# A hybrid encoder layer on eight cores: the first slot in ranges of contraction steps, and the norm weight folded into the split of x

## The chip, the cores and the metric

The kernel runs on the 8 cores of one Trainium2 chip. Each core computes 256 of the 2048 tokens from its own copy of the inputs and doesn't wait for the others. The time is that of the slowest core, in device microseconds.

## The reference

One layer, batch 1, 2048 tokens, width 1024, in float32: RMSNorm, one input projection whose columns feed a bidirectional gated linear recurrence (HGRN2, 4 heads of 128) and a bidirectional attention group (8 query heads, 2 key/value heads of 64, rotary positions), one output projection, residual, RMSNorm, SwiGLU, residual, RMSNorm. Cut to what the change touches:

```
h = _rmsnorm(x, norm1_w[l])              # y = x * rsqrt(mean(x*x) + EPS) * norm1_w
u = jnp.einsum('bld,de->ble', h, w_in[l])
u_q, u_ff, u_fb, u_i, u_g, a_q, a_k, a_v = jnp.split(u, splits, axis=-1)
f = lb + (1.0 - lb) * jax.nn.sigmoid(zf)  # decay, from u_ff and u_fb
k = (1.0 - lb) * jax.nn.sigmoid(-zf)      # keys of the recurrence; its values are u_i
```

## The kernel before, in words

Each core needs the recurrence states that reach its own 256 tokens from the rest, and all keys and values of the attention. So `project_and_recur` goes through eight **slots** of 256 tokens: 0 to 6 are the other cores' tokens (`SLOTS` = 7), of which it computes gates, values and attention keys/values; slot 7 is its own, with all columns. The order of work is written out by hand, engine by engine, with semaphores between.

Products are in float32 precision by three matmuls: both operands are split into a rounded part (`hi`, on ScalarE) and a remainder (`lo`, a subtraction), and PE adds hi\*hi, hi\*lo and lo\*hi for each of the `KD` = 8 contraction steps of 128 (`split_products`, L73). x comes transposed (`xT`, 128 x 8 x 256). It is multiplied by the norm weight in place (`scaled_by_gain`, L333): by POOL for each slot (`scale_x`, L442), for slot 0's first half by VectorE. ScalarE then rounds it (`round_x`, L549, two copies of 128x1024) and VectorE subtracts (`split_x`, L727). The factor rsqrt(...) is applied later, to the products (a row of it is made on PE from diagonals, `invert` and `spread_rstd`).

Weights come in chunks of 512 KB (128x1024) through a ring of four raw buffers (`RING`): SP loads chunk i once the remainder of chunk i - 4 is done, ScalarE rounds it (`round_chunk`), VectorE or POOL makes the remainder. The ten startup chunks are 0 and 1 (first half of the gate columns, k = 0 to 3 and 4 to 7), 2 and 3 (second half), 4 to 7 (values, two steps each), 8 and 9 (attention k/v). Of their remainders POOL makes 2, 5 and 8 (`by_dve`, L277). Half 2 of the gate columns, not needed before slot 4, is loaded in slot 0 (`next_half`, L296).

Slot j on PE: gate products for two pairs of heads (`gates`, L980; 96 matmuls of 256 columns), the row of rstd, turning the split attention keys of slot j - 1 (L1002), values (48 matmuls of 512 columns), k/v (48 of 256), turning and adding the recurrence's keys of slot j - 1. In slot 0 the first gate columns run in two halves of the contraction; the value and k/v products wait for all their weights. On ScalarE slot j is: sigmoids of the first pair, turned keys, `round_x(j + 1)`, sigmoids of the second pair, logarithms, (a half of weights), exponential, statistics of the next x, roots, values. On VectorE: row, gate inputs, `split_x(j + 1)`, keys, running sum, k/v, states, `invert(j + 1)` (the diagonals, L705), then `prepare_keys(j)` (the key chain from L771 to the split keys, L788). On POOL: scaling of x(j + 1), remainders, weighted keys, split of the values. Every projection matmul is recorded under lines 80 to 82, every DVE remainder under 692, POOL's under 436.

Before its first product PE makes `WARM_UP` = 48 transposes (L1062).

Of the kernel before, what the change touches and what calls it, by code (L numbers as in the profile page):

```python
# [137 lines left out]
def project_and_recur(nc, block, sem, const, mem, lb, one_less, q_prep, x_slots, xT_slots, norm1_w, w_halves, w_i, w_kv,  # L138
# [20 lines left out]
    WARM_UP = 48  # L159
# [62 lines left out]
    scaled_first, xT_first = sem("xT_first_half_scaled"), sem("xT_first_half_here")  # L222
    scaled, hi_ready, lo_ready = sem("xT_scaled"), sem("hT_hi_ready"), sem("hT_lo_ready")
# [125 lines left out]
    def _(sp):  # L349
# [156 lines left out]
    def _(act):  # L506
# [39 lines left out]
        def round_x_half(j, half):  # L546
            nc.scalar.activation(hT[j % 2][0][:, k_half(half), :], xT[:, k_half(half), :], ACT.Copy).then_inc(hi_ready, 1)
# [1645 lines left out]
```

## Time and profile before

| | us |
|---|---|
| runs shown | 706.92 and 707.50, median 707.21 |
| profiled execution | 706.76 |
| its span, core 1 (slowest) | 705.1 |
| spans of the other cores | 701.1 to 703.9 |
| PE busy (span of core 1) | 653.7 (93%) |
| DVE, ACT, POOL busy | 404.2 (57%), 387.7 (55%), 272.0 (39%) |
| DMA moved | 90.87 MB, mean 129 GB/s |

The rows further down are from core 1. A row of the timeline has the start in us, the duration in us, the engine, the line of the kernel, the operation, what it writes and reads, the shapes and a count; in brackets how long its engine stood idle before it and what ended that. PE is TensorE (matmuls are pipelined, so that the busy times of neighbours overlap), ACT ScalarE, DVE VectorE, POOL GpSimd, SPq the queue of DMA issues.

### The profile page before, as it was taken

How to read it: one execution, taken by the hardware profiler on the slowest of the kernel's cores; microseconds unless marked ns; L12 is line 12 of the kernel's file. 1: busy time of each engine (PE TensorE's matmuls, PEld its weight loads, DVE VectorE, ACT ScalarE, POOL GpSimd, SP SyncE). 2: the span in 40 equal slices, each digit the busy share in tenths (PEclk: the TensorE clock that was granted, in tenths of full speed). 3: DMA queues.
4: the chain of work that ended last, by engine and by line, in shares of the span. 5: the costliest groups of instructions: out<-in, count | busy, mean ns of one | idle time of the engine just before them, and what ended most of it. 6: DMA issues, size and time to landing. Idle time of an engine off the chain costs nothing.

```text
span 705.1 us, 11332 instructions; the slowest of 8 cores (701.1 to 705.1 us)
## 1 busy us (share of the span) xinstructions
PE 653.7 (93%) x4564; PEld 599.4 (85%) x4564; DVE 404.2 (57%) x617; ACT 387.7 (55%) x557; POOL 272.0 (39%) x152
## 2 busy tenths in 40 slices
PE   5987999999999999889976999979999999999994
PEld 5877899998989898889964778878799999999993
DVE  2657546456666651998738778854653333333334
ACT  3574727385747555598246777765553334334432
POOL 2245123063728162511135103204545555555550
PEclk9998999999999999999998999999999999999998
DMA  8872314062635414442620100106466666666621
GB/s 210 241 222 76 94 61 152 17 235 62 219 85 204 136 49 109 135 135 78 230 97 2 58 1 10 52 1 183 175 184 181 201 186 193 190 185 188 188 69 60
DMA packets 28866, 90.87 MB, mean 129 GB/s; under 512 B 6032, under 2 KB 8208, under 8 KB 27536
## 3 DMA queue, kind: packets, MB, share of 16 engines
q1 hardware_dynamic: 28816, 90.16, 42.0%
q8 instruction: 36, 0.59, 0.4%
q14 instruction: 14, 0.11, 0.1%
HBM read 84.91 MB, written 5.24 MB: 128 GB/s over the span
## 4 chain that ended last, share of the span: by engine, by line
PE 54%; DVE 8%; ACT 4%; issue 2%; DMA 2%; POOL 1%; SPq 0%; DVEq 0%; ACTq 0%
PE ps_gu L80 6%; PE ps_gu L82 6%; PE ps_gu L81 6%; PE ps_pv L1416 4%; PE ps_t L1402 3%; PE ps_y L2052 3%; PE ps_y L2053 3%; PE ps_y L2054 3%; PE ps_s L1391 2%; DMA w_raw<-in_w_halves 2%; PE ps_s L1392 2%; PE ps_value L80 2%; PE ps_value L82 2%; PE ps_value L81 2%; PE ps_gate L80 2%
## 5 line engine op out<-in xcount | busy, mean ns | idle before, releaser
L1874 POOL TENSOR_TENSOR gu_lo<-w_chunk,gu_hi 128x1024 fp32r<-128x1024 f32 x44 | 107.6, 2465 | 81.9 <-ACT gu_hi L1885 81.9
L80 PE MATMUL ps_gate<-hT_hi,w_half_hi 128*128 128x256 f32 x320 | 91.8, 287 | 11.7 <-DVE w_half_lo L692 6.3
L80 PE MATMUL ps_gu<-hT_hi,gu_hi 128*128 128x256 f32 x352 | 99.0, 281 | 0.4 <-POOL gu_lo L1874 0.4
L82 PE MATMUL ps_gu<-hT_hi,gu_lo 128*128 128x256 f32 x352 | 98.8, 281 | 0.0
L81 PE MATMUL ps_gu<-hT_lo,gu_hi 128*128 128x256 f32 x352 | 98.8, 281 | 0.0
L81 PE MATMUL ps_gate<-hT_lo,w_half_hi 128*128 128x256 f32 x320 | 91.3, 285 | 0.0
L82 PE MATMUL ps_gate<-hT_hi,w_half_lo 128*128 128x256 f32 x320 | 91.3, 285 | 0.0
L436 POOL TENSOR_TENSOR w_half_lo<-w_raw,w_half_hi 128x1024 fp32r<-128x1024 f32 x21 | 51.8, 2486 | 89.8 <-ACT w_half_hi L519 89.8
L80 PEld LDWEIGHTS ps_gate<-hT_hi,w_half_hi 128*128 128x128 f32 x320 | 62.3, 195 | 12.8 <-issue 12.5
L81 PEld LDWEIGHTS ps_gu<-hT_lo,gu_hi 128*128 128x128 f32 x352 | 67.4, 191 | 0.7
L80 PEld LDWEIGHTS ps_gu<-hT_hi,gu_hi 128*128 128x128 f32 x352 | 66.1, 188 | 1.8 <-issue 1.0
L82 PEld LDWEIGHTS ps_gu<-hT_hi,gu_lo 128*128 128x128 f32 x352 | 66.1, 188 | 0.0
L81 PEld LDWEIGHTS ps_gate<-hT_lo,w_half_hi 128*128 128x128 f32 x320 | 62.2, 194 | 0.3
L82 PEld LDWEIGHTS ps_gate<-hT_hi,w_half_lo 128*128 128x128 f32 x320 | 62.3, 195 | 0.0
L1564 ACT ACTIVATE probs_hi<-ps_t 128x512 fp32r<-128x512 f32 x64 | 38.1, 600 | 30.7 <-PE ps_t L1402 30.0
L519 ACT ACTIVATE w_half_hi<-w_raw 128x1024 fp32r<-128x1024 f32 x36 | 37.2, 1056 | 31.9 <-DMA w_raw<-in_w_halves 31.2
L1994 DVE TENSOR_TENSOR gate_up_inputs<-ps_gu,x_rstd_row 128x512 f32<-128x512 f32 x22 | 15.2, 692 | 68.7 <-PE ps_gu L82 68.7
L1665 DVE TENSOR_TENSOR probs_lo<-ps_t,probs_hi 128x512 fp32r<-128x512 f32 x64 | 43.0, 685 | 19.2 <-ACT probs_hi L1564 19.2
L80 PE MATMUL ps_value<-w_i_hi,hT_hi 128*128 128x512 f32 x128 | 52.6, 411 | 0.0
L1921 ACT ACTIVATE silu<-gate_up_inputs 128x256 f32<-128x256 f32 x22 | 9.3, 422 | 76.3 <-DVE gate_up_inputs L1994 76.3
L81 PE MATMUL ps_value<-w_i_lo,hT_hi 128*128 128x512 f32 x128 | 51.2, 400 | 0.0
L82 PE MATMUL ps_value<-w_i_hi,hT_lo 128*128 128x512 f32 x128 | 51.2, 400 | 0.0
(267 smaller groups left out, 1764.9 us busy)
## 6 DMA issues: line engine op xcount, KB each, us to landing
w_chunk<-in_w_gate_up SPq DMA_DIRECT2D x44, 512.0 KB, 4.6
w_raw<-in_w_halves SPq DMA_DIRECT2D x36, 512.0 KB, 8.4
w_chunk<-in_w_down SPq DMA_DIRECT2D x22, 512.0 KB, 3.7
x_row<-in_x_slots SPq DMA_DIRECT2D x16, 512.0 KB, 4.2
xT<-in_xT_slots SPq DMA_DIRECT2D x7, 1024.0 KB, 8.9
w_out_raw<-in_w_out SPq DMA_DIRECT2D x8, 512.0 KB, 5.2
w_raw<-in_w_i SPq DMA_DIRECT2D x4, 512.0 KB, 5.0
v_split_scratch<-v_stage SPq DMA_DIRECT2D x8, 256.0 KB, 3.0
```

The lines of the kernel that those rows point to most:

```text
L80: nc.tensor.matmul(out, s_hi(k), m_hi(k), start=(k == 0), stop=False)
L81: nc.tensor.matmul(out, s_hi(k), m_lo(k), start=False, stop=False)
L82: last = nc.tensor.matmul(out, s_lo(k), m_hi(k), start=False, stop=(k == steps - 1))
L436: nc.gpsimd.tensor_sub(lo, raw_part(i, steps), f32(hi)).then_inc(lo_pool, 1)
L519: nc.scalar.activation(hi, raw_part(i, steps), ACT.Copy).then_inc(chunk_hi, 1)
L1402: ins = nc.tensor.transpose(ps_t[j % 2][:, c * P:(c + 1) * P], probs[U % PROBS][:, (4 * j + c) * P:(4 * j + c + 1) * P], const["ident"][:, :])
L1416: ins = nc.tensor.matmul(ps_o[:, cols], v_split[:, c, 2 * j // GROUP, :], split[j % 2][:, c, :, :].rearrange("p h q -> p (h q)"), start=(c ...
L1564: nc.scalar.activation(probs_hi[u // 2 % 2][:, 4 * j:4 * j + 4, u % 2, :], ps_t[j % 2][:, :].rearrange("p (c q) -> p c q", q=P), ACT.Copy) ...
L1665: nc.vector.tensor_sub(lo, ps_t[j % 2][:, :].rearrange("p (c q) -> p c q", q=P), f32(hi)).then_inc(lo_ready, 1)
L1874: nc.gpsimd.tensor_sub(lo, raw[i % RING][:, :], f32(hi)).then_inc(lo_pool, 1)
L2052: nc.tensor.matmul(bank, act_hi[s][:, toks], d_hi[s][:, cols], start=first, stop=False)
L2053: nc.tensor.matmul(bank, act_hi[s][:, toks], d_lo[s][:, cols], start=False, stop=False)
```

## The change

The first slot's data come in four ranges of contraction steps (`X_PARTS`: 0-1, 2-3, 4-5, 6-7). SP loads weights and x of the first two ranges in transfers of 256 KB, in turn; chunk 1 and the second half of x follow whole. The norm weight is loaded by ScalarE's queue. ScalarE rounds x times the weight, one step (128x256) at a time with a per-partition scale; VectorE makes the remainder from the unscaled x with one scalar_tensor_tensor per step (x times weight minus the rounded part). POOL's and VectorE's multiplications go, in all slots. PE starts each range of the first gate columns (both halves of the columns) when it is there, and runs second gate columns, values and k/v of slot 0 chunk by chunk. All ten startup remainders are VectorE's. In slot 0 ScalarE rounds x of slot 1 ahead of the sigmoids. Half 2 is loaded, rounded and split in slot 1 instead of slot 0. The warm-up has 40 transposes and waits for one constant less.

```diff
-    WARM_UP = 48
+    WARM_UP = 40
...
-        return i < STARTUP and i % 3 != 2 or chunks[i][0] == "half" and chunks[i][1] // 2 in (S_Q, S_AQ, S_G)
+        return i < STARTUP or chunks[i][0] == "half" and chunks[i][1] // 2 in (S_Q, S_AQ, S_G)
...
-        return [half_of(j, pair) + BUFFERS] if j >= SAME_SIDE - 1 else [2] if (j, pair) == (0, 0) else []
+        return [half_of(j, pair) + BUFFERS] if j >= SAME_SIDE - 1 else [2] if (j, pair) == (1, 0) else []
...
+    X_PARTS = [range(0, 2), range(2, 4), range(4, 6), range(6, KD)]
+    def x_split(j, half=1):
+        return len(X_PARTS) + 2 * (j - 1) + half + 1
...
-        sp.dma_start(gain[:, :], norm1_w).then_inc(rows_here, 16)
-        for half, here in enumerate((xT_first, xT_here)):
-            sp.dma_start(xT[:, k_half(half), :], xT_slots[0, :, k_half(half), :]).then_inc(here, 16)
-            load_chunk(half)
+        src, _, _, steps = chunk_parts(0)
+        for part, here in enumerate((w_first, chunk_here[0])):
+            sp.dma_start(cut(raw_part(0, steps), X_PARTS[part]), cut(src, X_PARTS[part])).then_inc(here, 16)
+            sp.dma_start(cut(xT, X_PARTS[part]), cut(xT_slots[0], X_PARTS[part])).then_inc(xT_first[part], 16)
+        load_chunk(1)
+        sp.dma_start(xT[:, k_half(1), :], xT_slots[0, :, k_half(1), :]).then_inc(xT_here, 16)
...
-        pool.wait_ge(rows_here, 16)
-        pool.wait_ge(xT_here, 16)
-        scaled_by_gain(nc.gpsimd, k_half(1)).then_inc(scaled, 1)
-        for i in range(STARTUP):
-            if not by_dve(i):
-                remainder(i)
         for j in range(SLOTS):
-            scale_x(j + 1)
...
+        def round_x_part(j, ks):
+            for k in ks:
+                last = nc.scalar.activation(hT[j % 2][0][:, k, :], xT[:, k, :], ACT.Copy, scale=gain_of(k))
+            last.then_inc(hi_ready, 1)
         def round_x(j):
-            act.wait_ge(scaled, j + 1)
+            act.wait_ge(xT_here, 16 * (j + 1))
             wait_for(act, v_done, OT * (j - 1))
             for half in range(2):
-                round_x_half(j, half)
+                round_x_part(j, range(KD)[k_half(half)])
...
+        nc.scalar.dma_start(gain[:, :], norm1_w).then_inc(rows_here, 16)
+        act.wait_ge(const_ready, 1)
...
+        for part, (w_part, x_part) in enumerate(((w_first, xT_first[0]), (chunk_here[0], xT_first[1]))):
+            act.wait_ge(w_part, 16)
+            last = nc.scalar.activation(cut(w_hi, X_PARTS[part]), cut(raw_part(0, steps), X_PARTS[part]), ACT.Copy)
+            if part == 1:
+                last.then_inc(chunk_hi, 1)
+            act.wait_ge(rows_here, 16)
+            act.wait_ge(x_part, 16)
+            round_x_part(0, X_PARTS[part])
+        round_chunk(1)
+        act.wait_ge(xT_here, 16)
+        for ks in X_PARTS[2:]:
+            round_x_part(0, ks)
+        for i in range(2, 6):
             round_chunk(i)
...
         for j in range(SLOTS):
+            if j == 0:
+                round_x(j + 1)
             sigmoids(j, 0)
             if j > 0:
                 take_turned_keys(j - 1)
-            round_x(j + 1)
+                round_x(j + 1)
...
+        def split_x_part(j, ks, ready):
+            dve.wait_ge(hi_ready, ready)
+            for k in ks:
+                last = nc.vector.scalar_tensor_tensor(out=hT[j % 2][1][:, k, :], in0=xT[:, k, :], scalar=gain_of(k),
+                                                      in1=f32(hT[j % 2][0][:, k, :]), op0=ALU.mult, op1=ALU.subtract)
+            last.then_inc(lo_ready, 1)
...
             if (j, pair) == (0, 0):
+                for part, ks in enumerate(X_PARTS):
+                    pe.wait_ge(lo_ready, part + 1)
+                    wait_remainders(pe, min(part, 2))
+                    first_products(ps_g[0], ks, half_weights)
+                return
+            elif j == 0:
                 for part in range(2):
-                    pe.wait_ge(lo_ready, part + 1)
-                    wait_remainders(pe, part + 1)
+                    wait_remainders(pe, 3 + part)
+                    first_products(ps_g[1], range(KD)[k_half(part)], half_weights, 1)
+                return
...
+        def rest_of_first_slot():
+            first, steps = first_chunk["i", 0], CHUNK_K
+            first_tokens(lambda t: (ps_v[t][:, :], True), [(first + c, range(c * steps, (c + 1) * steps)) for c in range(KD // steps)],
+                         weights(wi_hi, wi_lo, slice(0, HGW)), v_done)
+            spread_rstd(0)
+            first, steps = first_chunk["kv", 0], 2 * CHUNK_K
+            first_tokens(kv_part, [(first + c, range(c * steps, (c + 1) * steps)) for c in range(KD // steps)],
+                         weights(wkv_hi, wkv_lo, slice(0, KVW)), kv_done)
...
-        pe.wait_ge(const_ready, 4)
+        pe.wait_ge(const_ready, 3)
```

`first_products` and `first_tokens` issue the same three matmuls per step as `split_products`; the first goes over both column halves for the given steps, the second waits for the remainder of each chunk and then goes over both token tiles for its steps.

## Rows read from the trace of the kernel before

**Rows 1.** Timeline of PE, core 1 (start us, us, line, operation, tiles, count, wait before)
```profile
13.55 0.35 PE L80 MATMUL ps_gate<-hT_hi,w_half_hi 128*128 128x256 f32 x1 [2.74 <-DVE w_half_lo L692]
...
18.79 0.55 PE L80 MATMUL ps_gate<-hT_hi,w_half_hi 128*128 128x256 f32 x1 [3.59 <-DVE w_half_lo L692]
...
46.52 0.40 PE L80 MATMUL ps_value<-w_i_hi,hT_hi 128*128 128x512 f32 x1
...
52.13 0.28 PE L80 MATMUL ps_gate<-hT_hi,w_half_hi 128*128 128x256 f32 x1
...
64.80 0.71 PE L977 MATMUL ps_turn<-rstd_diagonal,scan_ones 128*128 128x128 f32 x4 [1.10 <-DVE rstd_diagonal L705]
68.06 1.12 PE L1002 MATMUL ps_kv<-ident,k_split 128*128 128x128 f32 x4 [2.55 <-DVE k_split L788]
...
102.33 0.60 PE L1002 MATMUL ps_kv<-ident,k_split 128*128 128x128 f32 x4
```

**Rows 2.** PE's waits, 100 to 290 us: us in total, times, longest
```profile
PE ps_kv L1002 <- DVE k_split L788: 2.4, 3, 1.2
```

**Rows 3.** Stretches: busy PE, PEld, DVE, ACT, POOL, granted clock, DMA share, GB/s
```profile
20.00:25.00 5.00, 5.00 (x36) 5.00 (x36) 4.60 (x6) 1.23 (x3) 2.10 (x2) 0.80 0.83 250
...
70.00:75.00 5.00, 5.00 (x17) 3.95 (x16) 2.36 (x2) 4.95 (x7) 0.00 (x0) 0.68 0.23 67
```

**Rows 4.** Timeline of SP's queue at the start
```profile
1.72 0.42 SPq L354 DMA_DIRECT2D w_raw<-in_w_halves  x1
...
2.65 4.97 SPq L354 DMA_DIRECT2D w_raw<-in_w_halves  x3
```

**Rows 5.** DMA issues at 1.72 and 2.65: KB, us from issue to landing
```profile
w_raw<-in_w_halves SPq DMA_DIRECT2D x1, 512.0 KB, 9.3
...
w_raw<-in_w_halves SPq DMA_DIRECT2D x1, 512.0 KB, 11.0
```

**Rows 6.** Groups by line and shape, 0 to 340: busy, mean ns, idle before
```profile
L547 ACT ACTIVATE hT_hi<-xT 128x1024 fp32r<-128x1024 f32 x16 | 16.1, 1051 | 10.7 <-DVE xT L335 6.6 <-POOL xT L335 4.1
L569 ACT ACTIVATE log_decay<-sig_p,lb,one_less_lb 128x256 f32<-128x256 f32 x28 | 14.6, 594 | 0.1
...
L794 DVE SCALAR_TENSOR_TENSOR edge_states<-ps_state,slot_flags,edge_states 128x512 f32<-128x512 f32 x14 | 9.8, 743 | 0.0
```

**Rows 7.** Stretches again: DMA share and GB/s are the last two columns
```profile
17.00:19.50 2.50, 0.71 (x3) 0.75 (x4) 2.02 (x3) 2.50 (x4) 1.28 (x1) 0.81 0.03 11
...
24.00:38.65 14.65, 12.50 (x82) 11.21 (x81) 7.92 (x10) 9.20 (x11) 4.54 (x2) 1.00 0.98 304
```

**Rows 8.** Timeline of POOL, DVE and ACT, slots 0 and 1
```profile
38.76 3.96 POOL L335 TENSOR_TENSOR xT<-xT,norm_gain 128x2048 f32<-128x2048 f32 x1 [0.58 <-DMA xT<-in_xT_slots]
...
49.38 6.78 DVE L743 TENSOR_TENSOR_SCAN log_decay<-scan_ones,log_decay 128x257 f32<-128x257 f32 x4 [3.17 <-ACT log_decay L569]
...
50.38 5.23 POOL L436 TENSOR_TENSOR w_half_lo<-w_raw,w_half_hi 128x1024 fp32r<-128x1024 f32 x2 [7.66 <-ACT w_half_hi L519]
...
56.20 1.06 ACT L575 ACTIVATE sig_p<-log_decay 128x1024 f32<-128x1024 f32 x1 [3.65 <-DVE log_decay L743]
...
60.86 3.60 POOL L335 TENSOR_TENSOR xT<-xT,norm_gain 128x2048 f32<-128x2048 f32 x1
...
61.18 3.56 DVE L705 TENSOR_SCALAR rstd_diagonal<-ident,x_rstd 128x128 f32<-128x128 f32 x2
...
72.73 0.62 ACT L559 ACTIVATE sig_p<-sig_n 128x512 f32<-128x512 f32 x1
...
77.44 1.28 ACT L575 ACT_TABLE_LOAD   x1
...
81.20 2.44 DVE L743 TENSOR_TENSOR_SCAN log_decay<-scan_ones,log_decay 128x257 f32<-128x257 f32 x4
```

**Rows 9.** Timeline of DVE, the key chain of slots 1 and 3
```profile
92.93 0.43 DVE L778 TENSOR_TENSOR k_squares_then_scaled<-k_squares_then_scaled,k_norm_row 128x256 f32<-128x256 f32 x1
...
160.73 3.71 DVE L778 TENSOR_TENSOR k_squares_then_scaled<-k_squares_then_scaled,k_norm_row 128x256 f32<-128x256 f32 x1
```

More of the change, by code:

```diff
@@ L221, in project_and_recur @@
     row_done, row_ready = sem("rstd_row_done"), sem("rstd_row_ready")
-    scaled_first, xT_first = sem("xT_first_half_scaled"), sem("xT_first_half_here")
-    scaled, hi_ready, lo_ready = sem("xT_scaled"), sem("hT_hi_ready"), sem("hT_lo_ready")
+    xT_first, w_first = [sem(f"xT_first_columns_here{part}") for part in range(2)], sem("w_first_columns_here")
+    hi_ready, lo_ready = sem("hT_hi_ready"), sem("hT_lo_ready")
     z_ready = sem("gate_inputs_ready")
@@ L331, in k_half, with gain_of, cut @@
         return slice(half * KD // 2, (half + 1) * KD // 2)
-    def scaled_by_gain(eng, ks):
-        return eng.tensor_mul(xT[:, ks, :], xT[:, ks, :], gain[:, ks].unsqueeze(2).to_broadcast([P, ks.stop - ks.start, OWN]))
+    X_PARTS = [range(0, 2), range(2, 4), range(4, 6), range(6, KD)]
+    def x_split(j, half=1):
+        return len(X_PARTS) + 2 * (j - 1) + half + 1
+    def gain_of(k):
+        return gain[:, k:k + 1]
+    def cut(ap, ks):
+        return ap[:, ks.start:ks.stop, :]
     def full_keys(eng, d):
@@ L800, in startup_remainders @@
                     remainder(i)
+        _, w_hi, w_lo, steps = chunk_parts(0)
         dve.wait_ge(rows_here, 16)
-        dve.wait_ge(xT_first, 16)
-        scaled_by_gain(nc.vector, k_half(0)).then_inc(scaled_first, 1)
-        for half in range(2):
-            split_x_half(0, half)
-            startup_remainders([half])
+        dve.wait_ge(hi_ready, 1)
+        nc.vector.tensor_sub(cut(w_lo, X_PARTS[0]), cut(raw_part(0, steps), X_PARTS[0]), f32(cut(w_hi, X_PARTS[0])))
+        split_x_part(0, X_PARTS[0], 1)
+        dve.wait_ge(chunk_hi, 1)
+        nc.vector.tensor_sub(cut(w_lo, X_PARTS[1]), cut(raw_part(0, steps), X_PARTS[1]), f32(cut(w_hi, X_PARTS[1]))).then_inc(lo_dve, 1)
+        split_x_part(0, X_PARTS[1], 2)
+        startup_remainders([1])
+        for part in range(2, 4):
+            split_x_part(0, X_PARTS[part], part + 1)
         startup_remainders(range(2, 4))
@@ L978, in spread_rstd, with first_products, first_tokens @@
             last.then_inc(row_done, 1)
+        def first_products(bank, ks, stationary, n=0):
+            for half in range(2):
+                s_hi, s_lo = stationary(n, slice(half * P, (half + 1) * P))
+                m_hi, m_lo = tokens(0)
+                out = bank[:, half * OWN:(half + 1) * OWN]
+                for k in ks:
+                    nc.tensor.matmul(out, s_hi(k), m_hi(k), start=(k == half == 0), stop=False)
+                    nc.tensor.matmul(out, s_hi(k), m_lo(k), start=False, stop=False)
+                    last = nc.tensor.matmul(out, s_lo(k), m_hi(k), start=False, stop=(k == KD - 1 and half == 1))
+                if ks[-1] == KD - 1:
+                    last.then_inc(gated, 1)
+        def first_tokens(banks, chunk_list, moving, ready):
+            for c, ks in chunk_list:
+                wait_remainders(pe, c + 1)
+                for t in range(OT):
+                    (s_hi, s_lo), (m_hi, m_lo) = tokens(0, t), moving
+                    out, alone = banks(t)
+                    for k in ks:
+                        nc.tensor.matmul(out, s_hi(k), m_hi(k), start=(k == 0 and (alone or t == 0)), stop=False)
+                        nc.tensor.matmul(out, s_hi(k), m_lo(k), start=False, stop=False)
+                        last = nc.tensor.matmul(out, s_lo(k), m_hi(k), start=False, stop=(k == KD - 1 and (alone or t == OT - 1)))
+                    if ks[-1] == KD - 1 and (alone or t == OT - 1):
+                        last.then_inc(ready, 1)
         def gates(j, pair):
@@ L983, in gates @@
             if (j, pair) == (0, 0):
[L985 to L992 removed]
+                for part, ks in enumerate(X_PARTS):
[4 more added lines that the diff above has]
+            elif j == 0:
+                for part in range(2):
+                    wait_remainders(pe, 3 + part)
+                    first_products(ps_g[1], range(KD)[k_half(part)], half_weights, 1)
+                return
+            elif set_of(j) != set_of(j - 1):
                 wait_weights(pe, "half", half_of(j, pair))
```

50 lines of the change are left out of this document (13 added, 37 removed).

## The prediction

> **What bounds the kernel now.** I read the spans of all cores first: core 1 is the slowest, 705.1 us of the profiled execution's 706.76, so 1.66 us lie around the span; that execution is 0.45 us under the median of 707.21. The page's busy times then say that PE is busy in 93% of the span, so a gain must come from where PE waits or runs at the low clock. The timeline of PE shows where that is [rows 1]. PE's first product starts at 13.55 us after a wait of 2.74. At 15.20 it stops for 3.59, until the second half of x and of the first weights is there (18.79), and it stops once more ahead of the k/v products. At the end of slot 1's gates it waits 1.10 for the diagonals (until 64.80) and 2.55 for slot 0's split keys (until 68.06). Between those places it is full: the 24 value products from 46.52 to 52.13 take 5.61 us (0.234 each), the 96 gate products from 52.13 to 63.70 take 11.57 (0.1205 each). From 100 to 290 us it has only three waits for split keys, 2.4 us together [rows 2]. Two stretches run partly at the lower clock level (1.2 of 2.4 GHz) after the long waits: granted 0.80 in 20 to 25 us, 0.68 in 70 to 75 us [rows 3]. What the change can give is how much earlier the turn of slot 0's keys (68.06) comes, plus those 2.4 us. From the turn on the cores share nothing and PE works through, so all of it is carried to the end.
>
> **The start in ranges.** I assume that transfers go one after the other at the same rate whatever their cut. Today the second 512 KB lands at 1.72 + 9.3 = 11.0 us and the fourth at 2.65 + 11.0 = 13.65 [rows 4, 5]. In the new order the four transfers of 256 KB are the first 1 MB, so range 1 is complete at about 11.0; chunk 1 is third, and k = 4 to 7 of x is fourth, at 13.65. SP's three issues from 2.65 on took 4.97 us [rows 4], so it was held up by what it had queued; with two more transfers it is held longer, but chunks 2 and 3, which come behind, wait for 2 MB ahead of them anyway.
>
> ScalarE rounds x in pieces of 128x256 with the gain as scale. No row shows such a copy. It lies between a quarter of the 128x1024 copy, 1051/4 = 263 ns, and the 128x256 logarithm with two per-partition operands, 594 [rows 6]; I take 0.41 us per piece in a row and 0.5 for one alone, nearer the logarithm, whose shape it has. VectorE's new piece (scalar_tensor_tensor, 128x256) costs at most the 743 ns of one of twice its width [rows 6], and by its 256 columns no less than half of that, 372; I take 0.40. So range 2 is rounded at 13.7 + 0.9 = 14.6, split at 15.5, and PE starts it at 15.6; range 3 is split at 16.4, before PE needs it. Ranges 0 and 1 (24 products) are done between 10.6 and 14.5. From 15.6 PE has 24 + 48 gate products (8.6), 48 value products (11.2), 48 k/v products (5.8) and 0.3 for the row of rstd, to 41.5; then 96 gate products of slot 1 (11.5): **53.0** instead of 63.70.
>
> Today POOL does three of the ten startup remainders; VectorE now does all, at some 1.2 us each. They are due at 17.7, 18.8 (second gates' weights), 20.6 to 26.0 (values), 32.6 and 33.8 (k/v); PE asks for them at 18.5, 21.3, from 24.2 to 32.6, at 35.7 and 38.5. The least slack is 0.8 us; beyond it a late remainder would delay PE by as much. The shorter warm-up ends near 8.5 us and nobody waits for it. The gain's transfer has ScalarE's queue to itself.
>
> **x of slot 1.** The weight ring decides the next loads: chunk 5 may be loaded once chunk 1 is split (14.7), chunks 6 and 7 at 17.7 and 18.8. Today DMA is idle from 17.0 to 19.5 for this (share 0.03), and from 24 to 38.65 it moves 304 GB/s at a share of 0.98 [rows 7]. Chunk 5 now fills the time to 18.3, the rest begins near 19.7. Until x of slot 1 is in, two value chunks, x rows, k/v weights and x itself are to come, 4.2 MB, with up to 0.6 MB of slot 1's x rows among them: at 304 GB/s 13.8 to 15.7 us. x lands at X = 33.5 to 35.4; I take 34.8. Today POOL starts on it at 38.76, released by its landing [rows 8].
>
> Here the Trainium skill speaks against the change: "DMA: Bandwidth & Descriptors", section "Measured (HBM→SBUF, 128 partitions, SWDGE, issued from GpSimd)", asks for transfers of 1 MiB or more, as each has a fixed cost of some 2.0 us. Were that paid one after the other, four pieces would land, by an estimate from the page's fit, over 3 us later than two. The trace doesn't bear it out for queued transfers: two more of 512 KB landed within 2.6 us of the second [rows 4, 5].
>
> **Slot 0 to the turn.** ScalarE now rounds x of slot 1 ahead of the sigmoids: eight pieces, 3.4 us from X. Behind it in its queue stand the sigmoids, whose inputs are ready at 36.9, so they wait 1.3 us for it. Then come a table load, 1.28, and two pairs of sigmoids and the logarithms: in slot 1 the second pair, a load and the logarithms take 72.73 to 77.44, 4.7, and the first pair 1.3. The running sum takes 6.78 today, with POOL subtracting two chunks beside it, and 2.44 in slot 1, where POOL rests [rows 8]. The load, rounding and remainder of half 2 move to slot 1 (on SP behind the store of slot 0's keys), so slot 0 pays 2.44. From the exponential (56.20) to the turn (68.06) it is 11.86 today; of it the two diagonals, 3.56, started just after POOL's scaling of x [rows 8], lose some 3.1 to that scaling, which goes. So the turn is at X + 3.4 + 1.3 + 6.0 + 0.1 + 2.5 + 8.8 = X + 22.1 = **56.9**, 11.2 us earlier. This chain is now last, and not PE, ready since 53.0. VectorE's split of x (eight pieces beside ScalarE's) ends near 40.6, ahead of PE's 41.5.
>
> **Slots 1 to 7.** Rounding x goes from 2.0 to 3.4 us in each slot, 1.4 more on the chain to the split keys. Against it POOL's scaling goes: a 128x256 multiplication of the key chain took 3.71 us beside it for slot 3's keys and 0.43 without it for slot 1's [rows 9]. The chain gets 3.3 - 1.4 = 1.9 shorter, and the three waits, 1.2 the longest [rows 2], go. With pieces of 0.594 the 1.4 becomes 2.7 and some tenths stay. Half 2's remainder now lengthens slot 1's running sum by 4.3, but slot 1's keys are split 2.6 us after 92.93 [rows 9], at 95.5, and PE turns them at 102.33 [rows 1]: 6.8 us of cover.
>
> **Sum.** 11.2 + 2.4 = 13.6 us. For the clock after the turn I take nothing, since PE still waits some 4 us there; 1.6 either way is possible (0.68 in 5 us). 706.76 - 13.6 = 693.2, from the median **693.6**.
>
> **Rivals.** (a) *The clock falls in the first slot.* PE now gets four short bursts with waits of about 2.1, 1.0 and 1.1 us. For it: the wait of 3.59 after a burst of 1.65 was followed by the low level [rows 1, 3]; against: the one of 2.74 was not. If all 72 gate products from 15.6 on ran at half clock, PE would end 8.6 later, at 61.6, and be last: turn at 62.0, total 698.7. The Trainium skill has this in "TensorE: Matmul & The Clock Gate", section "HAM oscillation — how this bites in real kernels", which advises to "do all K-tiles for one M-tile before DMA-waiting", the opposite of what is done here. (b) *The transfers are the limit.* If smaller pieces, or eight cores loading at once, cost what earlier issues gain, x of slot 1 lands at 38.65 as today: turn at 60.8, 7.3 + 2.4 gained, 697.5. For it: a DMA share of 0.98 already; against: the idle 2.5 us are filled. (c) *The chain is shorter* and PE's 53.0 the bound: turn at 53.4 and no fall of the clock: 14.7 + 2.4 + 1.6 gained, 688.5. It needs x near 31 us. (d) *A scaled piece costs as much as a whole tile*, 1.06 us, 8.5 per slot: the turn moves back by 5.1, and in the three slots whose keys are late already the chain is 6.5 - 3.3 = 3.2 longer, so that 9.6 us are added there where 2.4 were to go: 11.2 - 5.1 - 9.6 = -3.5, or **711**, slower than before. It decides from 0.95 us per piece on. Against it stands the 594 of the nearest row.
>
> **Numbers.** Forecast 0.55 (own range 690.5 to 696.5, from X between 33 and 36.5, the pieces' bounds and the clock), (a) 0.12, (b) 0.16, (c) 0.13, (d) 0.04. A difference of 2%, 14.1 us, is about what a measurement of this kernel can tell from no change; it lies at 693.1, inside the forecast's range. Faster by over 2%: 0.24 of the forecast's 0.55, (c), and 0.04 of (a) and (b), where they come in part: 0.41. Slower by over 2% needs (d) beyond its price: 0.02. Within 2%: 0.57. The range reaches to (c) below and past (a) and (b) above, 688 to 700.
>
> **What would show it.** After: PE's first gate product at 10 to 11 us, the last wait of the first slot ending near 15.6 and none ahead of the k/v products, slot 1's gates ending near 53, the turn near 57 behind split keys, a scaled copy near 0.5 us, the key chain's multiplication at 0.43 in every slot, no wait for the split keys of slots 3 to 5. The forecast is wrong if the turn lies outside 55 to 59, if PE waits for x of slot 1 ahead of its gates, or if later slots get new waits for split keys.

## The result, and the profile after

The changed kernel took 695.06 us (median) against 706.92 of the kernel before on the same chips: ratio 0.9834, 95% interval 0.9816 to 0.9851, so 11.9 us or 1.7% less. (Medians here and below hold every execution; ratios leave out those that a disturbed die made longer.) Its profiled execution took 695.62, with a span of 693.7 on core 3, the slowest.

**The place that the prediction speaks of**, first as the timeline of PE, core 3, against [rows 1]:

```profile
9.54 0.38 PE L1006 MATMUL ps_gate<-hT_hi,w_half_hi 128*128 128x256 f32 x1 [0.53 <-DVE hT_lo L737]
12.21 0.38 PE L1006 MATMUL ps_gate<-hT_hi,w_half_hi 128*128 128x256 f32 x1 [0.99 <-DVE hT_lo L737]
16.34 0.38 PE L1006 MATMUL ps_gate<-hT_hi,w_half_hi 128*128 128x256 f32 x1 [2.50 <-DVE hT_lo L737]
...
55.02 0.28 PE L82 MATMUL ps_gate<-hT_hi,w_half_lo 128*128 128x256 f32 x1
...
56.13 0.71 PE L996 MATMUL ps_turn<-rstd_diagonal,scan_ones 128*128 128x128 f32 x4 [0.83 <-DVE rstd_diagonal L716]
59.44 1.11 PE L1051 MATMUL ps_kv<-ident,k_split 128*128 128x128 f32 x4 [2.60 <-DVE k_split L802]
```

The first gate product comes at 9.54 instead of 13.55, the last wait of the first slot ends at 16.34 instead of 18.79, slot 1's gates end at 55.30 instead of 63.70, and the turn of slot 0's keys comes at 59.44 instead of 68.06. The wait of 2.60 for the split keys is still there, as long as before: both sides of it moved.

PE's waits from 100 to 290 us, against [rows 2], have lost those for split keys; one for keys of the core's own slot is left, which the kernel before has behind 290 us:

```profile
PE ps_gate L80 <- DVE r_neg_k L725: 3.6, 1, 3.6
```

The chain to the turn, as the timeline of ScalarE and VectorE:

```profile
37.57 3.32 ACT L546 ACTIVATE hT_hi<-xT,norm_gain 128x256 fp32r<-128x256 f32 x8 [1.72 <-DMA xT<-in_xT_slots]
38.92 1.29 DVE L725 TENSOR_TENSOR sig_n<-ps_gate,rstd_row 128x512 f32<-128x512 f32 x2
...
40.91 1.28 ACT L559 ACT_TABLE_LOAD   x1
...
46.01 2.09 ACT L569 ACTIVATE log_decay<-sig_p,lb,one_less_lb 128x256 f32<-128x256 f32 x4
...
48.13 2.44 DVE L757 TENSOR_TENSOR_SCAN log_decay<-scan_ones,log_decay 128x257 f32<-128x257 f32 x4 [4.75 <-ACT log_decay L569]
...
50.61 1.06 ACT L575 ACTIVATE sig_p<-log_decay 128x1024 f32<-128x1024 f32 x1 [1.21 <-DVE log_decay L757]
...
55.60 0.48 DVE L716 TENSOR_SCALAR rstd_diagonal<-ident,x_rstd 128x128 f32<-128x128 f32 x2
...
58.96 0.43 DVE L802 TENSOR_TENSOR k_split<-k_rotated,k_split 128x256 fp32r<-128x256 f32 x1
```

x of slot 1 lands at 37.57, and from there the chain follows almost without a gap: eight roundings in 3.32 us, a table load, sigmoids and logarithms, a running sum of 2.44 (before 6.78), diagonals of 0.48 for two (before 3.56 [rows 8]). The groups by line and shape, 0 to 340 us, give the new pieces' price, single ones among them (against [rows 6]):

```profile
L546 ACT ACTIVATE hT_hi<-xT,norm_gain 128x256 fp32r<-128x256 f32 x64 | 26.7, 500 | 6.0 <-DMA xT<-in_xT_slots 6.0
L737 DVE SCALAR_TENSOR_TENSOR hT_lo<-xT,norm_gain,hT_hi 128x256 fp32r<-128x256 f32 x64 | 26.4, 481 | 18.3 <-ACT hT_hi L546 18.3
```

Why x lands only then is in the stretches (the last two columns are DMA share and GB/s, the one before them the granted clock), against [rows 3, 7]:

```profile
17.00:19.50 2.50, 2.50 (x16) 2.50 (x15) 2.44 (x4) 2.16 (x3) 0.00 (x0) 0.62 0.83 244
19.50:24.00 4.50, 4.50 (x34) 4.50 (x33) 3.83 (x11) 2.25 (x3) 0.00 (x0) 0.83 0.77 204
24.00:37.57 13.57, 13.57 (x71) 11.39 (x70) 5.06 (x8) 6.85 (x10) 0.00 (x0) 1.00 0.98 304
...
15.00:20.00 5.00, 3.66 (x22) 3.66 (x23) 4.90 (x11) 4.44 (x7) 0.00 (x0) 0.76 0.81 250
20.00:25.00 5.00, 5.00 (x40) 5.00 (x40) 4.18 (x7) 1.98 (x3) 0.00 (x0) 0.90 0.84 227
60.00:65.00 5.00, 5.00 (x14) 3.99 (x13) 2.15 (x5) 4.43 (x10) 0.00 (x0) 0.50 0.22 65
65.00:70.00 5.00, 5.00 (x29) 4.33 (x28) 2.22 (x6) 4.94 (x9) 0.00 (x0) 0.96 1.00 269
```

The hole in 17 to 19.5 is filled (share 0.83 against 0.03), but from 19.5 to 24 us DMA moves 204 GB/s at a share of 0.77, and the last stretch runs at the same 304 GB/s as before. SP issued the transfer of x at 23.09, against 26.65 before; it took 14.5 us to land, against 12.0. So of 3.6 us by which the issue moved, 2.4 were lost in the queue. Over the eight cores it is the same: the issue goes from 26.3 to 23.1 in the mean, and the time to the landing from 12.0 to 14.5. The last two rows show what the wait for the turn leaves behind: a granted clock of 0.50 for five microseconds.

**All eight cores.** One core is a small sample: x of slot 1 landed between 34.9 and 40.3 us before, by core. The table gives means over the eight cores of each kernel's profiled execution, read from the same rows on each core: X, the landing of x of slot 1 (start of the first instruction that waits for it); G, the start of the last gate product of slot 1; T, the turn; R, span less T. In three kernels ScalarE is busy when x lands, so that X can't be read (–); in e1 one core is left out for this. Times are best compared by the ratio, taken against the kernel before on the same chips: its median differs between the groups of runs (705.62 to 708.28), and beside e10 to e13 the executions that count for the ratio scatter most (705.66 to 715.69), so that these intervals are wide.

| kernel | X | G | T | T - X | R | median | ratio (95%) |
|---|---|---|---|---|---|---|---|
| before | 38.3 | 61.5 | 67.1 | 28.8 | 635.5 | 706.92 | 1 |
| the change | 37.6 | 54.7 | 59.4 | 21.8 | 631.5 | 695.06 | 0.9834 (0.9816–0.9851) |
| e1, POOL scales | 37.7 | 56.4 | 64.9 | 27.2 | 634.8 | 702.97 | 0.9940 (0.9920–0.9960) |
| e2, half 2 in slot 0 | 35.8 | 52.9 | 61.5 | 25.6 | 631.6 | 699.04 | 0.9875 (0.9845–0.9904) |
| e3, sigmoids first | – | 56.5 | 58.5 | – | 629.1 | 693.71 | 0.9809 (0.9791–0.9826) |
| e4, whole transfers | 35.3 | 52.3 | 57.1 | 21.8 | 631.1 | 694.63 | 0.9821 (0.9797–0.9845) |
| e5, POOL's remainders | 37.2 | 54.4 | 59.0 | 21.8 | 631.2 | 695.65 | 0.9847 (0.9819–0.9875) |
| e6, folding alone | – | 60.8 | 63.2 | – | 630.6 | 698.07 | 0.9894 (0.9866–0.9922) |
| e8, x behind rows | 39.1 | 55.9 | 60.9 | 21.8 | 631.4 | 698.39 | 0.9869 (0.9843–0.9894) |
| e9, key chain first | 37.0 | 53.6 | 54.1 | 17.2 | 630.9 | 689.60 | 0.9760 (0.9735–0.9785) |
| e10, folding and half 2 | – | 60.3 | 60.8 | – | 629.3 | 696.95 | 0.9821 (0.9773–0.9868) |
| e11, PE kept busy | 36.9 | 54.4 | 58.8 | 21.9 | 629.0 | 691.51 | 0.9758 (0.9712–0.9804) |
| e12, e10 and key chain first | 36.5 | 60.1 | 60.6 | 24.1 | 629.0 | 695.79 | 0.9819 (0.9773–0.9865) |
| e13, e9 and whole transfers | 35.6 | 53.0 | 53.5 | 17.9 | 630.7 | 687.64 | 0.9703 (0.9657–0.9749) |

From before to after the mean span falls by 11.6: 0.7 from X, 7.0 from T - X, 3.9 from R. R holds the waits for split keys that went (on the eight cores 1.4 to 3.9 us between 70 and 300 us, 2.7 in the mean). It also holds what the clock costs behind the turn. An estimate of that is 15 us times what the granted clock of the 15 us behind T lacks to 1.00: in the mean 2.4 us before and 2.0 after, 0.8 in e6, 0.2 in e3, and nothing in e9 to e13. Some 0.8 us of the 3.9 stay open.

### The profile page after: what moved, and what is told of

It reads as the page before. It is cut to its first block, busy times and chain, and to the rows that moved or that the text cites. A ratio compares the mean times of both kernels' runs of the same rounds, so it can differ in the third digit from the quotient of the medians.

```text
span 693.7 us, 11398 instructions; the slowest of 8 cores (686.8 to 693.7 us)
## 1 busy us (share of the span) xinstructions
PE 651.1 (94%) x4556; PEld 597.3 (86%) x4556; DVE 395.9 (57%) x668; ACT 397.4 (57%) x606; POOL 237.6 (34%) x141
## 4 chain that ended last, share of the span: by engine, by line
PE 78%; DVE 9%; ACT 5%; DMA 4%; issue 2%; POOL 1%; SPq 0%; DVEq 0%; ACTq 0%
PE ps_gu L80 6%; PE ps_gu L82 6%; PE ps_gu L81 6%; PE ps_value L80 4%; PE ps_value L81 4%; PE ps_value L82 4%; PE ps_gate L80 4%; PE ps_gate L82 4%; PE ps_gate L81 4%; DMA xT<-in_xT_slots 4%; PE ps_pv L1470 4%; PE ps_t L1456 3%; PE ps_y L2106 3%; PE ps_y L2107 3%; PE ps_y L2108 3%
## 5 line engine op out<-in xcount | busy, mean ns | idle before, releaser
L80 PE MATMUL ps_gate<-hT_hi,w_half_hi 128*128 128x256 f32 x288 | 81.9, 284 | 5.4 <-DVE r_neg_k L725 5.4
L445 POOL TENSOR_TENSOR w_half_lo<-w_raw,w_half_hi 128x1024 fp32r<-128x1024 f32 x20 | 50.3, 2534 | 99.2 <-ACT w_half_hi L516 99.2
L81 PE MATMUL ps_gate<-hT_lo,w_half_hi 128*128 128x256 f32 x288 | 81.6, 283 | 0.0
L82 PE MATMUL ps_gate<-hT_hi,w_half_lo 128*128 128x256 f32 x288 | 81.6, 283 | 0.0
L80 PEld LDWEIGHTS ps_gate<-hT_hi,w_half_hi 128*128 128x128 f32 x288 | 55.4, 192 | 6.1 <-issue 5.8
L81 PEld LDWEIGHTS ps_gate<-hT_lo,w_half_hi 128*128 128x128 f32 x288 | 55.5, 193 | 0.3
L82 PEld LDWEIGHTS ps_gate<-hT_hi,w_half_lo 128*128 128x128 f32 x288 | 55.5, 193 | 0.0
L1708 DVE TENSOR_REDUCE half_max<-ps_s 128x1 f32<-128x1024 f32 x32 | 39.0, 1222 | 17.0 <-PE ps_s L1446 16.3
L1456 PE MATMUL ps_t<-ident,probs 128*128 128x128 f32 x256 | 39.2, 286 | 9.3 <-DVE probs_lo L1719 9.3
L516 ACT ACTIVATE w_half_hi<-w_raw 128x1024 fp32r<-128x1024 f32 x35 | 35.8, 1052 | 18.7 <-DMA w_raw<-in_w_halves 18.3
L80 PE MATMUL ps_value<-w_i_hi,hT_hi 128*128 128x512 f32 x112 | 46.3, 414 | 0.0
```

What stands on the lines that cost most here:

```text
L80: nc.tensor.matmul(out, s_hi(k), m_hi(k), start=(k == 0), stop=False)
L81: nc.tensor.matmul(out, s_hi(k), m_lo(k), start=False, stop=False)
L82: last = nc.tensor.matmul(out, s_lo(k), m_hi(k), start=False, stop=(k == steps - 1))
L445: nc.gpsimd.tensor_sub(lo, raw_part(i, steps), f32(hi)).then_inc(lo_pool, 1)
L516: nc.scalar.activation(hi, raw_part(i, steps), ACT.Copy).then_inc(chunk_hi, 1)
L1456: ins = nc.tensor.transpose(ps_t[j % 2][:, c * P:(c + 1) * P], probs[U % PROBS][:, (4 * j + c) * P:(4 * j + c + 1) * P], const["ident"][:, :])
```

## The experiments

Each run is the changed kernel with one edit, where nothing else is said; the cuts of code leave out what only prepares the edit.

### Folding and half 2

**e1: POOL scales x of slots 1 to 7 again.**

```diff
+            pool.wait_ge(xT_here, 16 * (j + 2))
+            scaled_by_gain(nc.gpsimd, slice(0, KD)).then_inc(scaled, 1)
-                round_x_part(j, range(KD)[k_half(half)])
+                nc.scalar.activation(hT[j % 2][0][:, k_half(half), :], xT[:, k_half(half), :], ACT.Copy).then_inc(hi_ready, 1)
```

> The changed kernel, but with POOL multiplying x of slots 1 to 7 by the norm weight as before, ScalarE rounding it in two whole copies and VectorE subtracting (slot 0 stays as changed). Theory (the turn of slot 0's keys follows the landing of x of slot 1 by a chain of some 22 us, and POOL's scaling stands in that chain and delays VectorE beside it): the scaling adds 3.8 us and the copies save 1.3 in slot 0, the diagonals of slot 1 lose 3.1 beside the scaling of x of slot 2, and three waits for split keys of 2.4 us in all come back: 695.1 + 8.0 = 703 us. Rival (what the folding saves on POOL it costs again on ScalarE and VectorE, eight pieces for two): 694 to 697. Rival (PE's earlier start is what gained): no more than 2.4 slower, 697.5.

Measured: 702.97 us, ratio 0.994 (0.992 to 0.996). On core 5 the timeline of POOL, VectorE and PE shows the price ahead of the turn:

```profile
56.98 3.60 POOL L341 TENSOR_TENSOR xT<-xT,norm_gain 128x2048 f32<-128x2048 f32 x1
57.30 3.55 DVE L724 TENSOR_SCALAR rstd_diagonal<-ident,x_rstd 128x128 f32<-128x128 f32 x2
60.91 1.23 PE L1005 MATMUL ps_turn<-rstd_diagonal,scan_ones 128*128 128x128 f32 x4 [5.13 <-DVE rstd_diagonal L724]
```

Two diagonals that take 0.48 us in the changed kernel last as long as POOL's multiplication beside them. The waits for split keys of later slots are back too (three, 2.0 us in all on this core). Without the folding, two thirds of the gain are gone.

**e6: the folding alone**, on the kernel before.

```diff
-            scaled_by_gain(nc.gpsimd, slice(0, KD)).then_inc(scaled, 1)
+                last = nc.scalar.activation(hT[j % 2][0][:, k, :], xT[:, k, :], ACT.Copy, scale=gain_of(k))
```

> The kernel before with the folding alone: norm weight as scale of the rounding and of the remainder of x in all slots, POOL scales nothing; start, order, remainders and half 2 as before. Theory: x of slot 1 lands as before (about 38.7 us); slot 0's chain loses POOL's scaling of x ahead of the rounding and the two stalled diagonals (some 3 us), the running sum stays at 6.8 us beside POOL; the turn comes 3 to 6 us earlier than before, and the three waits for split keys (2.4 us) go: about 700, 698 to 702. Rival 1 (folding only removes the later waits): 704 to 705.5. Rival 2 (folding is the whole gain, order and ranges bring nothing): 694 to 696.

Measured: 698.07, ratio 0.9894 (0.9866 to 0.9922): 7.5 us of the 11.9, within the theory's range. The turn came 3.9 us earlier in the mean, and R is 4.9 lower, twice the theory's 2.4: the waits for split keys went (2.7), and the clock behind the turn costs some 1.6 less by the estimate above.

**e2: half 2 back in slot 0.** One edit: `(j, pair) == (1, 0)` becomes `(0, 0)` again.

> The changed kernel with half 2 of the gate weights loaded, rounded and split in slot 0 again. Theory (chain bound): the running sum of slot 0 takes 6.8 us beside POOL's two subtractions instead of 2.4, so the turn comes 4.3 later and the total is 699.4 us (698 to 701). Rival (PE is the bound up to the turn): 695, as the chain has slack.

Measured: 699.04, ratio 0.9875 (0.9845 to 0.9904). On core 4 VectorE's running sum and POOL's two subtractions beside it:

```profile
47.53 6.78 DVE L757 TENSOR_TENSOR_SCAN log_decay<-scan_ones,log_decay 128x257 f32<-128x257 f32 x4 [5.51 <-ACT log_decay L569]
...
48.53 5.22 POOL L445 TENSOR_TENSOR w_half_lo<-w_raw,w_half_hi 128x1024 fp32r<-128x1024 f32 x2 [46.02 <-ACT w_half_hi L516]
```

6.78 again instead of 2.44, and T - X grows from 21.8 to 26.2 on five of the eight cores (24.6 to 25.0 on the others). By the ratios moving half 2 is worth some 3 us, though the intervals just overlap (0.9845 and 0.9851); T - X shows it on every core. It is an edit that the change's name doesn't mention.

**e10: folding and half 2 alone**, e6 with the edit of e2 the other way round.

> The kernel before with two edits alone: the norm weight folded into rounding and remainder of x in all slots, and half 2 of the weights moved from slot 0 to slot 1. Start in two halves, POOL's start-up remainders and the place of the sigmoids stay as before. Theory (these two are the whole gain; ranges, remainders and the new place of the sigmoids bring nothing): 694 to 697, the time of the change. Rival (the start in ranges brings what the prediction gave it, x of slot 1 some 3 us earlier): 698 to 700, since that is then missing.

Measured: 696.95, ratio 0.9821 (0.9773 to 0.9868), at the upper end of the theory, and by ratio not to be told from the whole change. But it gets there by another way, as PE's timeline on core 6 shows:

```profile
15.26 0.55 PE L80 MATMUL ps_gate<-hT_hi,w_half_hi 128*128 128x256 f32 x1 [3.62 <-DVE w_half_lo L685]
29.12 0.50 PE L80 MATMUL ps_value<-w_i_hi,hT_hi 128*128 128x512 f32 x1 [1.30 <-DVE w_i_lo L685]
37.50 0.58 PE L80 MATMUL ps_kv<-w_kv_hi,hT_hi 128*128 128x256 f32 x1 [2.08 <-DVE w_kv_lo L685]
...
62.29 0.60 PE L996 MATMUL ps_kv<-ident,k_split 128*128 128x128 f32 x4
```

No wait stands ahead of the turn: here PE is last (T is 0.56 behind G on every core), and the chain is ready. In the changed kernel G is 5.6 us earlier, and then T comes 4.7 behind it. So the ranges did what they were to do for PE, and the chain didn't use it.

### The start

**e4: the first 1 MB in two transfers of 512 KB**, so that ranges 0 and 1 start together.

```diff
-            sp.dma_start(cut(raw_part(0, steps), X_PARTS[part]), cut(src, X_PARTS[part])).then_inc(here, 16)
-            sp.dma_start(cut(xT, X_PARTS[part]), cut(xT_slots[0], X_PARTS[part])).then_inc(xT_first[part], 16)
+        load_chunk(0)
+        sp.dma_start(xT[:, k_half(0), :], xT_slots[0, :, k_half(0), :]).then_inc(xT_first[0], 16)
```

> The changed kernel with the first 1 MB in two transfers of 512 KB (chunk 0, then k = 0 to 3 of x) instead of four of 256 KB. Theory: ranges 0 and 1 start together, when the second has landed, 2 to 3 us later, but chunk 1 and the rest of x, which set PE's steady start, and x of slot 1 are where they were: 695.1 us (694 to 696.5), and no later turn. Rival (PE's early start gained): 2 to 3 us slower, 697.5. Rival (small transfers cost extra): faster by 1 or more.

Measured: 694.63, ratio 0.9821 (0.9797 to 0.9845): the early pieces gain nothing. In its profiled execution x lands 2.3 us earlier than in the changed kernel's, and the times don't show it. Whether that is the cut or chance stays open; the other pair that differs in this, e9 and e13 below, has it the same way, 37.0 against 35.6.

**e5: POOL makes three startup remainders again** (`i < STARTUP and i % 3 != 2`).

> Of the start-up remainders, POOL makes three of ten again (chunks 2, 5 and 8), everything else as in the change. Theory (the turn of slot 0's keys is set by the landing of x of slot 1 plus some 22 us, and the start-up remainders have slack): the turn stays within 1 us of 59.4 us, total 694 to 696. Rival (the change gained by taking remainders from POOL, or VectorE is relieved by giving them back): the total moves by 2 us or more, to 697 and above if POOL's remainders are late for the values, to 693 and below if VectorE was the limit of the first slot.

Measured: 695.65, ratio 0.9847 (0.9819 to 0.9875). Nothing, as the theory said: two of the eight cores show a wait for POOL's k/v remainder (0.5 and 1.8 us), ahead of a chain that is later still.

**e3: x of slot 1 rounded behind the first pair of sigmoids**, as in the kernel before.

```diff
-            if j == 0:
-                round_x(j + 1)
             sigmoids(j, 0)
             if j > 0:
                 take_turned_keys(j - 1)
-                round_x(j + 1)
+            round_x(j + 1)
```

> The changed kernel with x of slot 1 rounded behind the first pair of sigmoids in slot 0, as before. Theory: x of slot 1 lands at some 37.5 us and the sigmoids' inputs are ready at 39.6, so with the old order the first pair of sigmoids fills what is now waiting; the chain ends only some 0.8 us later, and PE waits 1 to 2 us more for the split of x, which the turn hides: 695.9 us (695 to 697). Rival (the order is a main part of the gain): 698 or more.

Measured: 693.71, ratio 0.9809 (0.9791 to 0.9826). Theory and rival were both wrong: undoing this part doesn't cost, it seems to gain 1 to 2 us, though the intervals overlap. ScalarE's timeline on core 3:

```profile
34.23 1.28 ACT L559 ACT_TABLE_LOAD   x1
37.35 0.63 ACT L559 ACTIVATE sig_p<-sig_n 128x512 f32<-128x512 f32 x1 [1.84 <-DVE sig_n L723]
...
38.56 3.30 ACT L546 ACTIVATE hT_hi<-xT,norm_gain 128x256 fp32r<-128x256 f32 x8
```

The table for the sigmoids is loaded at 34.23, in time in which ScalarE has nothing to do; in the changed kernel the rounding, which needs no such load, waits for x, and the load of 1.28 stands behind it, on the chain (40.91 above). The theory had missed that a rounding put first also holds the load behind it. PE's gates wait longer for x here (1.8 to 2.0 us on each core), but PE wasn't last. The turn comes only 0.9 us earlier in the mean; the larger part is in R, 2.4 lower. Ahead of the turn PE now waits once, 0.5 to 2.0 us, and on seven cores the granted clock behind it stays at 1.00.

### What sets the turn

**e8: SP issues x of slot 1 behind the rows of x** (`load_rows(1)` ahead of `load_x(1)`).

> In the change, SP issues the transfer of x of slot 1 behind the rows of x of slot 1 instead of ahead of them; nothing else. Theory (turn = landing of x of slot 1 + 22 us): x lands 2 to 4 us later, the turn and the total come later by the same amount as the landing, to within 0.7 us: 697 to 699. Rival (PE, ready near 56 us, or another chain sets the turn): the landing moves and the total does not, 695 to 696.

Measured: 698.39, ratio 0.9869 (0.9843 to 0.9894), 0.0035 or 2.5 us above the change; the intervals just overlap (0.9843 and 0.9851), so that the total alone doesn't show it. In the profiled execution X rose by 1.5 in the mean, less than expected, and T by the same 1.5. SP issued x at 31.0 instead of 23.1 in the mean, and it landed after 8.1 us instead of 14.5: the landing hangs on what is to be moved by then more than on the issue. In the 32 core traces of the changed kernel, e4, e5 and e8, T - X lies between 21.81 and 21.88. So in these kernels the turn follows x.

**e9: the key chain first.** In slot 0 the statistics and roots of slot 1's x, the diagonals and slot 0's key chain go ahead of the logarithms and the running sum.

```diff
+            if j == 0:
+                statistics(1)
+                roots(1)
+                take_values(0, 0)
+                key_roots(0)
+                take_values(0, 1)
+                logarithms(0)
+                exponentials(0)
+                continue
...
+            if j == 0:
+                take_kv(0)
+                invert(1)
+                prepare_keys(0)
+                running_sum(0)
+                carry(1)
+                continue
```

> In the change, in slot 0 only, the statistics and roots of slot 1's x, its diagonals and slot 0's key chain go ahead of slot 0's logarithms and running sum on ScalarE and VectorE. Theory (ScalarE's and VectorE's order behind x of slot 1 is what sets the turn, not PE): the split keys are ready before PE wants them, the turn falls to 55 to 57 us, PE bound, and the total to 690 to 692.5. Rival (the running sum is then late for slot 0's contribution, or the first slot's low clock takes what is given): the turn comes earlier but a new wait follows it, total 694 or more.

Measured: 689.60, ratio 0.976 (0.9735 to 0.9785), somewhat better than expected. The split keys are there 2.2 us ahead of the turn on core 3 (timeline of VectorE and PE):

```profile
53.15 0.42 DVE L811 TENSOR_TENSOR k_split<-k_rotated,k_split 128x256 fp32r<-128x256 f32 x1
...
55.79 0.60 PE L1067 MATMUL ps_kv<-ident,k_split 128*128 128x128 f32 x4
```

Now the turn is PE's (T is 0.56 behind G on every core), 5.3 us earlier than in the change, without a wait, and the clock granted from 55 to 75 us is 1.00 on all cores. The exponential behind the running sum, now later, holds up POOL's weighted keys, these VectorE's gate inputs of slot 1 (2.07 us on core 3) and so the sigmoids, and PE waits 0.3 to 1.1 us for turned keys behind them.

**e11: PE kept busy.** Transposes of the identity, which nothing reads, fill the two waits ahead of the turn.

```diff
+            if j == 1:
+                keep_busy(8)
             spread_rstd(j)
+            if j == 1:
+                keep_busy(14)
             turn_attention_keys(j - 1)
```

> The change, with 8 transposes of the identity on PE ahead of its wait for slot 1's diagonals and 14 ahead of its wait for slot 0's split keys; nothing reads them. Theory (the waits of some 1.8 and 2.6 us let the granted clock fall, and the stretch behind the turn pays 2 to 4 us for it on most cores): the turn stays at the landing of x of slot 1 plus 21.8 us, the clock in 60 to 65 us is above 0.9 on all cores, total 691 to 693.5. Rival 1 (the low clock there is made up by later waits): 694.5 to 696. Rival 2 (the transposes themselves delay the turn): 696 or more.

Measured: 691.51, ratio 0.9758 (0.9712 to 0.9804). PE's timeline and the stretches behind, core 3:

```profile
56.65 1.69 PE L1099 MATMUL ps_state<-ident 128*128 128x128 f32 x14
59.31 0.66 PE L1051 MATMUL ps_kv<-ident,k_split 128*128 128x128 f32 x4 [0.97 <-DVE k_split L802]
```

```profile
60.00:65.00 5.00, 5.00 (x23) 4.00 (x22) 2.15 (x5) 4.56 (x11) 0.00 (x0) 1.00 0.18 58
```

The turn stays at X + 21.9; the granted clock from 60 to 65 is 1.00 on every core, where the changed kernel had 0.50 on core 3; the same five microseconds hold 23 products instead of 14. R falls by 2.5 in the mean. Work that nobody needs makes the kernel faster, by 3.5 us in the medians; the intervals of the ratios (up to 0.9804, from 0.9816) don't overlap.

### Both together

**e12: e10 with the key chain first**, so the start in halves and e9's order (in slot 0 the rounding is ahead of the sigmoids, as in e9).

> Folding and half 2 alone, as in the run of these two, and in slot 0 the rounding of x of slot 1, both pairs of sigmoids, and then slot 1's statistics, its diagonals and slot 0's key chain ahead of the logarithms and the running sum; the start stays in two halves as before. It differs from the kernel with the key chain first by the start alone. Theory (with the key chain out of the way PE's own work from the first range on sets the turn, so that the start in ranges is now worth some 3 us, 18.8 against 16 us): 691.5 to 693.5, against 689.6 with ranges. Rival (the start in ranges is worth nothing here either, the landing of x of slot 1 still decides): 689 to 690.5.

Measured: 695.79, ratio 0.9819 (0.9773 to 0.9865): the same as e10, and later than the theory by 2 us. **e13: e9 with e4's transfers**:

> The kernel with the key chain first, and the first 1 MB again in two transfers of 512 KB, so that ranges 0 and 1 start together. Theory (PE waits for range 2 in any case, so starting ranges 0 and 1 early saves nothing even where PE sets the turn): 689 to 690.5, the time of the kernel with the key chain first. Rival (PE sets the turn and the early products count): 691 to 693.

Measured: 687.64, ratio 0.9703 (0.9657 to 0.9749), below the theory's 689; by the intervals not to be told from e9, and the fastest here. PE's timeline on core 1 of e13, and on core 7 of e12:

```profile
12.76 0.39 PE L1021 MATMUL ps_gate<-hT_hi,w_half_hi 128*128 128x256 f32 x1 [3.91 <-DVE hT_lo L745]
...
54.83 0.60 PE L1066 MATMUL ps_kv<-ident,k_split 128*128 128x128 f32 x4
```

```profile
14.93 0.55 PE L80 MATMUL ps_gate<-hT_hi,w_half_hi 128*128 128x256 f32 x1 [5.12 <-DVE w_half_lo L696]
18.46 0.55 PE L80 MATMUL ps_gate<-hT_hi,w_half_hi 128*128 128x256 f32 x1 [0.64 <-DVE w_half_lo L696]
...
39.21 0.39 PE L80 MATMUL ps_kv<-w_kv_hi,hT_hi 128*128 128x256 f32 x1 [1.85 <-DVE w_kv_lo L696]
...
63.99 0.60 PE L1014 MATMUL ps_kv<-ident,k_split 128*128 128x128 f32 x4
```

e13 starts late, at 12.76, and then has no wait in the whole slot. e12 starts later, stops again for the second half and for the k/v weights, and its granted clock on this core is 0.50 from 15 to 20 us and 0.67 from 20 to 25, against 0.77 and 1.00 on core 1 of e13. In the mean the changed start puts PE 7 us earlier (G 53.0 against 60.1). The theory had counted only the 3 us of the first wait; waits for later weights (on each core of e12, for value weights 2.1 to 3.8 on four and for k/v weights 0.6 to 2.3 on five) and the clock come on top. e12 and e13 differ in POOL's remainders and the warm-up too; these parts weren't run apart in this pair.

## Why the prediction came out as it did

The total of 695.06 lies 1.5 us above the forecast of 693.6 and within its own range. That it is so near is in part luck: in the mean of the cores the turn gave 7.7 us of the 11.2, and what follows it 3.9 where 2.4 were forecast. Two of the prediction's own signs of being wrong came, too: the turn, 59.44 on core 3 and 59.4 in the mean, lies outside 55 to 59, and on three of the eight cores PE waits for x of slot 1 ahead of its gates (0.7 to 0.8 us). Step by step:

- **The chain from x to the turn**: X + 22.1 forecast, X + 21.87 measured, from 29.3. All its terms held: a rounding piece 0.41 in a row (3.32 for eight) and 0.45 in pairs, VectorE's 0.41, the running sum 2.44, the diagonals without POOL. One premise was off without a price: the sigmoids' inputs were ready at 40.2 (38.92 and 1.29), not 36.9, but still ahead of the rounding's end at 40.9. e1 and e2 show the two largest terms separately.
- **X, the term that was mis-sized**: 34.8 forecast, 37.57 measured, a gain of 1.2 instead of 4. The sum took 304 GB/s from 19.7 us on, and 4.2 to 4.8 MB. The stretches show 204 GB/s until 24 and 304 only then, 5.0 MB in all (4.3 us by 204 and 13.57 by 304). By these numbers about half of the 2.8 us is the slower stretch (4.3 us at 204 instead of 304, 1.4 us), the rest the larger amount. The hole was filled as predicted, but from 24 us on DMA was as full before as after (a share of 0.98, 304 GB/s), and e8 shows that an issue moved by 8 us moves the landing by 1.5. This is rival (b) in one term: over the eight cores X moved by 0.7 us. The time, 695.06, accordingly lies between the forecast and (b)'s 697.5.
- **PE's start**: range 2 at 16.34, not 15.6, and gates until 55.30, not 53.0. Rival (a)'s mechanism came in part: a granted clock of 0.76 and 0.90 from 15 to 25 us on core 3, by estimate some 1.7 us of PE's work (5 times 0.24 and 0.10); five of the eight cores had 0.50 to 0.76 from 15 to 20 us, the others 1.00. It cost nothing there, as PE waited for the keys in any case. Nor did the clock fare better with the start in halves: its mean over the cores from 15 to 20 us is 0.79 after and 0.68 before, from 20 to 25 us 0.95 and 0.82. The Trainium skill ("TensorE: Matmul & The Clock Gate", section "HAM oscillation — how this bites in real kernels") advises against such short bursts between DMA waits. Here the clock agrees on those five cores; against the kernel before, neither the mean clock nor the time does.
- **The transfers' cut**: by the Trainium skill's rule of 1 MiB or more ("DMA: Bandwidth & Descriptors", section "Measured (HBM→SBUF, 128 partitions, SWDGE, issued from GpSimd)") four transfers of 256 KB should do worse than e4's two of 512 KB. The ratios, 0.9834 and 0.9821 with overlapping intervals, show no loss; but x of slot 1 landed earlier with the larger transfers in both pairs (35.3 against 37.6, 35.6 against 37.0), so that a loss of a microsecond or two in X isn't excluded.
- **The later waits**: 2.4 forecast. They went, and the key chain's multiplication takes 0.42 to 0.43 us in every slot, where slot 3's took 3.71 before [rows 9]. R fell by 2.8 between the two slowest cores, by 3.9 in the mean of all, of which the waits are 2.7.
- **The clock after the turn**: taken as no change, with 1.6 us either way. That held, 2.4 us lost before and 2.0 after by the estimate above, as both kernels wait there. But it is a price that can be had back: in e11 the clock is 1.00 behind the turn, and R fell by 2.5.
- **Rivals (c) and (d)**: PE wasn't last, it waited 0.83 and 2.60 ahead of the turn; and a scaled piece costs 0.50 us in the mean, not 1.06.

What the prediction didn't see is that the start and the chain only pay together. With the start in halves, putting the key chain first gives nothing (0.9821 and 0.9819), since PE is last; with the changed start it gives some 5 us (0.9834 to 0.976). And the changed start gives nothing measurable on the chain of e10 (0.9821 against 0.9834), since the chain is last. Of the change's parts the folding carries most of the gain (0.9894 alone), and with half 2 all of it that can be measured (0.9821); the start in ranges was worth nothing until the key chain moved, and the rounding ahead of the sigmoids nothing at all. What stays open is how much of X is chance of one execution: leaving out e8, means of X from 35.3 to 37.7 stand among the kernels with the changed start, whose issues differ little.

## What to carry to other kernels

Two engines that end within a few microseconds of each other at one point have to be moved both: read the later one's chain back to its first cause, and look for work in it (here logarithms and a running sum) that the point doesn't need. When an edit moves a transfer's issue, don't take the gain of the issue for that of the landing: sum the bytes ahead of it, stretch by stretch, at each stretch's own rate, and on more cores than one. And a wait of a few microseconds ahead of long work on PE can cost its length and then the lower clock behind it, as here at the turn: look at the granted clock behind each such wait.

## What the hardware showed that was not expected

- 22 transposes that nothing reads, in waits of 0.8 to 2.0 us (none on one core) and 2.0 to 2.6 us, kept the granted clock at 1.00 behind the turn on every core and made the kernel faster (0.9758 against 0.9834).
- VectorE's work of 0.48 us took 3.55 beside a POOL multiplication of 3.60, and a running sum of 2.44 took 6.78 beside POOL's subtractions of 5.22: beside POOL's multiplications and subtractions VectorE lost 3.1 of 3.6 and 4.3 of 5.2 us.
- The landing of the same transfer of x differs between cores by 5.3 us in one execution before (34.94 to 40.27) and 4.3 after (36.07 to 40.37), though each core loads the same amount.
- The same 1 MB of x, issued at 31.0 instead of 23.1 us (means over the cores, e8 against the change) behind 1 MB of other data, landed 1.5 us later.
